# Differential-attention heads normed in pairs on VectorE, with four output buffers and outputs turned three tasks later

### What does this kernel compute?

```python
A_HEADS = 4;  A_V = 128;  BLOCK = 128          # 256 tokens: two blocks
def rms_norm(x, g):
    y = x * lax.rsqrt(jnp.mean(x * x, axis=-1, keepdims=True) + EPS)
    return y * g
def hybrid_mixer(h, ...):
    proj = h @ w_in                             # q, k, v of A, B, C, forget gate, merge gates
    oa = diff_attention(qa, ka, va, lam, rel_bias)     # softmax(..) - lam * softmax(..), times v
    oa = (rms_norm(oa, subln_g) * (1.0 - lam_init)).reshape(B_, S, A_W)
    ob = dilated_attention(...)
    oc = forgetting_attention(...)
    merged = (gates[:, :, 0] * (oa @ w_br_a) + gates[:, :, 1] * (ob @ w_br_b)
              + gates[:, :, 2] * (oc @ w_br_c))
    return merged @ w_out
```

### What does the change do?

The squares' sums of two tasks go to two columns of `stat`, and after every second task of A VectorE makes both reciprocal roots at once (`newton`, three steps on two columns) and multiplies both outputs. GpSimd's part, with its two semaphores, goes. `o_tok` has four buffers, and the squares themselves go to a buffer of their own. A task's output is transposed three tasks later, and in the list behind the first fills of that task, ahead of turn_probs, in place of ahead of its scores. The operations of the forget gate stand three tasks later. At the end of the mixer a unit of the merge stands between the last transposes. The sign of the gain `subg` is turned, to go with `newton`, which starts from a negative value.

```diff
--- before.py
+++ after.py
@@ -154,27 +154,25 @@
                  (14, qk(8) + merge(0, 1)), (16, qk(9) + merge(1, 0)), (18, merge(1, 1))):
         fills[t], fills[t + 1] = f[:len(f) // 2], f[len(f) // 2:]
 
-    fills[6] = fills[6][:2] + [("forget", None, {})] + fills[6][2:]
-    fills[7] = fills[7][:2] + [("forget_turn", None, {})] + fills[7][2:]
-    fills[8] = fills[8][:2] + [("cumsum", None, {})] + fills[8][2:]
+    fills[9] = fills[9][:2] + [("forget", None, {})] + fills[9][2:]
+    fills[10] = fills[10][:2] + [("forget_turn", None, {})] + fills[10][2:]
+    fills[11] = fills[11][:2] + [("cumsum", None, {})] + fills[11][2:]
     ops = qk(0) + va
     for t in range(20):
         f = fills[t]
         cut = max(1, len(f) - 1 - (len(f) > 3))
-        if t > 1:
-            ops += [("turn_out", None, dict(t=t - 2))]
         ops += [("scores", None, dict(t=t))]
         ops += [("weigh", None, dict(t=t))]
         if t:
             ops += [("finish", None, dict(t=t - 1))]
 
-        ops += f[:cut] + [("turn_probs", None, dict(t=t))]
-        if t:
-            ops += [("norm_out", None, dict(t=t - 1))]
+        ops += f[:cut] + [("turn_out", None, dict(t=t - 3))] * (t > 2) + [("turn_probs", None, dict(t=t))]
+        if t in (2, 4, 6, 8):
+            ops += [("norm_out", None, dict(t=t - 2))]
         ops += f[cut:] + [("values", None, dict(t=t))]
     final = merge(2, 0) + merge(2, 1)
-    ops += [("turn_out", None, dict(t=18))] + final[:1]
-    ops += [("finish", None, dict(t=19)), ("turn_out", None, dict(t=19))] + final[1:]
+    ops += [("turn_out", None, dict(t=17))] + final[:1] + [("turn_out", None, dict(t=18)), ("finish", None, dict(t=19))]
+    ops += final[1:2] + [("turn_out", None, dict(t=19))] + final[2:]
     ops += [("turn_merged", None, {})]
     for n in range(2):
         ops += wide("out", w_out, KB, n * 512, 512, n=n)
@@ -418,6 +416,7 @@
         wr_hi = place("wr_hi", [P, KB, NE], F32R)
         wr_lo = place("wr_lo", [P, KB, NE], F32R)
         stat = place("stat", [P, 64])
+        sub_junk = place("sub_junk", [P, 2 * HD])
         lf = place("lf", [P, NT, C_HEADS])
         lf_t = place("lf_t", [P, 3, NT, C_HEADS])
         ft = place("ft", [NE, S])
@@ -438,7 +437,7 @@
         arena3 = at[0]
         prob = place("prob", [P, 2, 3 * S])
         prob_t = place("prob_t", [P, 2, 3 * S])
-        o_tok = place("o_tok", [P, 2, P])
+        o_tok = place("o_tok", [P, 4, P])
         ot_hi = place("ot_hi", [P, OW, S], F32R)
         ot_lo = place("ot_lo", [P, OW, S], F32R)
 
@@ -565,8 +564,6 @@
         o_taken = sem("o_taken")
         o_normed = sem("o_normed")
         sub_sum = sem("sub_sum")
-        sub_rstd = sem("sub_rstd")
-        pool_step = sem("pool_step")
         out_turned = sem("out_turned")
         ot_high = sem("ot_high")
         x_ready = sem("x_ready")
@@ -659,16 +656,6 @@
                 return 2 * A_HEADS + 3 * (2 * (pair - 4) + half)
             return N_BIAS
 
-        def rstd(step, TS, y, h, t):
-
-
-            step(TS(y.bitcast(I32), h.bitcast(I32), -0.5, float(0x5F3759DF - (1 << 22)), ALU.mult, ALU.add))
-            for _ in range(2):
-                step(TS(t, y, y, h, ALU.mult, ALU.mult))
-                step(TS(y, t, 1.5, y, ALU.subtract, ALU.mult))
-            step(TS(t, y, y, h, ALU.mult, ALU.mult))
-            return TS(y, t, 1.5, y, ALU.subtract, ALU.mult)
-
         def tile_done(engine, i, unit, a):
 
             if i == 0:
@@ -821,21 +808,6 @@
                             pattern=[[-P, NT], [1, S]], channel_multiplier=-1).then_inc(consts_made, 1)
             mod_begin(0, 1, 0)
             mod_begin(0, 2, 1)
-            steps = [0]
-
-            def step(ins):
-
-                steps[0] += 1
-                ins.then_inc(pool_step, 1)
-                pool.wait_ge(pool_step, steps[0])
-
-            def sub_norms(l):
-
-                for t in range(2 * A_HEADS):
-                    pool.wait_ge(sub_sum, 8 * l + t + 1)
-                    h, y = stat[:, SS:SS + 1], stat[:, SR:SR + 1]
-                    step(g.tensor_scalar(h, h, 0.5 / (2 * HD), 0.5 * EPS, ALU.mult, ALU.add))
-                    rstd(step, g.tensor_scalar, y, h, stat[:, 26:27]).then_inc(sub_rstd, 1)
 
             with nc.allow_non_contiguous_dma(reason="gains as columns"):
                 for n, g_ in enumerate((norm_mix_g[0], norm_ffn_g[0], norm_mix_g[1], norm_ffn_g[1])):
@@ -847,11 +819,9 @@
                 pool.dma_start(wf[:, 1], w_in[1, :, FC:GC].rearrange("(kb p) n -> p kb n", p=P))\
                     .then_inc(late_landed, 16)
                 pool.dma_start(wr[:], w_router[0].rearrange("(kb p) n -> p kb n", p=P)).then_inc(late_landed, 16)
-            sub_norms(0)
             pool.wait_ge(x_ready, 8)
             mod_begin(1, 1, 3)
             mod_begin(1, 2, 4)
-            sub_norms(1)
 
             pool.wait_ge(misc_read, plan.part_ready[1, 2])
             for i in range(NT):
@@ -1408,7 +1378,7 @@
                             pe.wait_ge(o_normed, 8 * l + a["t"] + 1)
                         else:
                             pe.wait_ge(o_taken, a["n"] + 1)
-                        pe.transpose(ps[:, 7, 0:P], o_tok[:, a["t"] % 2, :], ident[:]).then_inc(out_turned, 1)
+                        pe.transpose(ps[:, 7, 0:P], o_tok[:, a["t"] % 4, :], ident[:]).then_inc(out_turned, 1)
                     elif kind == "turn_merged":
                         turn_merged(l)
                         sum_columns(2 * l + 1, 0)
@@ -1803,22 +1773,27 @@
 
                         pair, i = tasks[a["t"]]
                         RDEN = RDENS[a["t"] % 2]
-                        o = o_tok[:, a["t"] % 2, :]
+                        o = o_tok[:, a["t"] % 4, :]
                         dve.wait_ge(values_done, a["n"] + 1)
                         if pair < 4:
                             TS(o, ps[:, 6, 0:P], stat[:, RDEN:RDEN + 1], None, ALU.mult).then_inc(o_taken, 1)
                             dve.wait_ge(o_taken, a["n"] + 1)
-                            V.tensor_tensor_reduce(o_tok[:, (a["t"] + 1) % 2, :], o, o, 1.0, 0.0, ALU.mult, ALU.add,
-                                                   stat[:, SS:SS + 1]).then_inc(sub_sum, 1)
+                            V.tensor_tensor_reduce(sub_junk[:], o, o, 1.0, 0.0, ALU.mult, ALU.add,
+                                                   stat[:, SS + i:SS + i + 1]).then_inc(sub_sum, 1)
                         else:
                             for half in range(2):
                                 cols = slice(half * HD, (half + 1) * HD)
                                 ins = TS(o[:, cols], ps[:, 6, cols], stat[:, RDEN + half:RDEN + half + 1], None, ALU.mult)
                                 ins.then_inc(o_taken, 1) if half else step(ins)
-                    elif kind == "norm_out" and tasks[a["t"]][0] < 4:
-                        o = o_tok[:, a["t"] % 2, :]
-                        dve.wait_ge(sub_rstd, 8 * l + a["t"] + 1)
-                        STT(o, o, stat[:, SR:SR + 1], subg[:, l, :], ALU.mult, ALU.mult).then_inc(o_normed, 1)
+                    elif kind == "norm_out":
+
+                        y, h, t = [stat[:, c:c + NT] for c in (SR, SS, 26)]
+                        dve.wait_ge(sub_sum, 8 * l + a["t"] + 2)
+                        step(TS(h, h, 0.25 / HD, 0.5 * EPS, ALU.mult, ALU.add))
+                        newton(y, h, t)
+                        for i in range(NT):
+                            o = o_tok[:, (a["t"] + i) % 4, :]
+                            STT(o, o, stat[:, SR + i:SR + i + 1], subg[:, l, :], ALU.mult, ALU.mult).then_inc(o_normed, 1)
                     elif kind == "turn_out":
                         _, i = tasks[a["t"]]
                         dve.wait_ge(ot_high, a["n"] + 1)
@@ -2065,7 +2040,7 @@
                         V.tensor_tensor_reduce(lam_junk[:], lamv[:, l, 2 * k, :], lamv[:, l, 2 * k + 1, :], 1.0, 0.0,
                                                ALU.mult, ALU.add, lam_s[:, l, k:k + 1]).then_inc(lam_sum, 1)
                         dve.wait_ge(lam_sum, 2 * l + k + 1)
-                    step(TS(subg[:, l, :], subg[:, l, :], lam_init(l) - 1.0, None, ALU.mult))
+                    step(TS(subg[:, l, :], subg[:, l, :], 1.0 - lam_init(l), None, ALU.mult))
                 dve.wait_ge(lam_exp, 1)
                 for l in range(DEPTH):
                     step(TT(neg_lam[:, l:l + 1], lam_s[:, l, 3:4], lam_s[:, l, 2:3], ALU.subtract))
```

### What did one profiled run look like?

One profiled execution on the slowest core, in us unless ns is written; L12 is line 12 of the kernel. 1 busy time (PEld: TensorE's weight loads), 2 busy tenths in 40 slices (PEclk: granted clock), 3 DMA queues, 4 the chain that ended last, 5 costly groups with the idle time before them and its releaser, 6 DMA issues.

```text
span 2000.0 us, 30976 instructions
## 1 busy us (share of the span) xinstructions
PE 1884.7 (94%) x10098; PEld 1604.0 (80%) x10098; DVE 1533.5 (77%) x1905; ACT 1242.6 (62%) x1607; POOL 105.3 (5%) x165
## 2 busy tenths in 40 slices
PE   3889998999998899999799999999999999999996
PEld 3778986789997788877688888888888888888885
DVE  6765767655556755675699898999989999899998
ACT  2444543455555454444478787787878878788784
POOL 2232000000000430000100000000000000000000
PEclk8989999999999999999799999999999999999998
DMA  9875667556664854665399999998999989999993
GB/s 291 289 215 153 190 220 238 170 171 181 186 200 149 241 159 118 207 228 165 135 337 382 316 390 343 361 378 320 385 343 361 377 321 388 337 370 373 326 379 130
DMA packets 327332, 541.09 MB, mean 271 GB/s; under 512 B 20499, under 2 KB 140105, under 8 KB 327257
## 3 DMA queue, kind: packets, MB, share of 16 engines
q1 hardware_dynamic: 318354, 534.85, 77.8%
q10 hardware_dynamic: 8552, 5.15, 0.9%
q0 software_dynamic: 352, 0.12, 0.1%
HBM read 538.96 MB, written 1.09 MB: 270 GB/s over the span
## 4 chain that ended last, share of the span: by engine, by line
PE 84%; DVE 7%; issue 3%; POOL 2%; ACT 2%; DMA 1%; ACTq 0%; SPq 0%; DVEq 0%
PE ps L1198 25%; PE ps L1200 24%; PE ps L1199 24%; PE ps L1552 2%; DVE mod L1733 1%; PE ps L1402 1%; PE ps L1357 1%; PE ps L1529 1%; DVE w_lo L1723 1%; DMA raw<-in_w_mod 1%; POOL stat L667 1%; PE ps L1239 1%; PE ps L1377 1%; ACT w_hi L962 1%; DVE merged L1842 1%
## 5 line engine op out<-in xcount | busy, mean ns | idle before, releaser
L1944 DVE TENSOR_TENSOR e_lo<-e_raw,e_hi 128x1024 fp32r<-128x1024 f32 x672 | 786.4, 1219 | 29.0 <-ACT e_hi L1085 12.0
L1085 ACT ACTIVATE e_hi<-e_raw 128x1024 fp32r<-128x1024 f32 x672 | 704.5, 1062 | 160.4 <-PE ps L1200 160.3
L1198 PE MATMUL ps<-e_hi,xg_hi 128*128 128x512 f32 x896 | 355.0, 396 | 1.4 <-issue 1.4
L1200 PE MATMUL ps<-e_hi,xg_lo 128*128 128x512 f32 x896 | 349.9, 390 | 0.0
L1199 PE MATMUL ps<-e_lo,xg_hi 128*128 128x512 f32 x896 | 349.6, 390 | 0.0
L1723 DVE TENSOR_TENSOR w_lo<-raw,w_hi 128x1024 fp32r<-128x1024 f32 x184 | 219.6, 1199 | 104.7 <-ACT w_hi L962 100.8
L1198 PE MATMUL ps<-ht_hi,w_hi 128*128 128x256 f32 x864 | 250.8, 290 | 3.2 <-DVE ht_lo L1708 2.2
L1199 PE MATMUL ps<-ht_lo,w_hi 128*128 128x256 f32 x864 | 246.2, 285 | 0.0
L1200 PE MATMUL ps<-ht_hi,w_lo 128*128 128x256 f32 x864 | 246.1, 285 | 0.0
L962 ACT ACTIVATE w_hi<-raw 128x1024 fp32r<-128x1024 f32 x184 | 188.7, 1034 | 78.7 <-PE ps L1200 50.2
L1200 PEld LDWEIGHTS ps<-e_hi,xg_lo 128*128 128x128 f32 x896 | 168.6, 188 | 36.2
(11 more groups left out here) (231 smaller groups left out, 2385.7 us busy)
## 6 DMA issues: line engine op xcount, KB each, us to landing
e_raw<-in_w_exp_gate SPq DMA_DIRECT2D x224, 512.0 KB, 5.4
e_raw<-in_w_exp_up SPq DMA_DIRECT2D x224, 512.0 KB, 6.0
e_raw<-in_w_exp_down SPq DMA_DIRECT2D x224, 512.0 KB, 5.3
raw<-in_w_in SPq DMA_DIRECT2D x136, 512.0 KB, 5.1
raw<-in_w_mod SPq DMA_DIRECT2D x96, 512.0 KB, 5.2
raw<-in_w_ff_gate SPq DMA_DIRECT2D x22, 512.0 KB, 4.7
raw<-in_w_ff_up SPq DMA_DIRECT2D x22, 512.0 KB, 4.0
raw<-in_w_ff_down SPq DMA_DIRECT2D x22, 512.0 KB, 4.4
```

Of the source, the lines that this page charges most:

```text
L1085: A(e_hi[:, hl, :], e_raw[:, slot, :], copy).then_inc(e_high, 1)
L1198: mm(dst, lhs[0], rhs[0], start=start, stop=False)
L1200: return mm(dst, lhs[1], rhs[0], start=False, stop=stop)
L1944: TT(e_lo[:, k % HE, :], e_raw[:, k % RE, :], e_hi[:, k % HE, :].bitcast(F32), ALU.subtract)\
```

### How long did it take before?

| | |
|---|---|
| time, median of 3 (range) | 2000.57 us (2000.51 to 2001.59) |
| profiled execution: time, span | 2001.92 us, 2000.0 us |
| busy, whole span | TensorE 1884.7 us (94%), VectorE 1533.5 us (77%), ScalarE 1242.6 us (62%), GpSimd 105.3 us (5%) |
| branch A of layer 0, 60 to 190 us | TensorE 115.8, VectorE 79.3, ScalarE 59.5, GpSimd 39.9 us busy |
| branch A of layer 1, 640 to 745 us | TensorE 95.5, VectorE 70.0, ScalarE 52.0, GpSimd 38.4 us busy |
| weights of `w_in`, one unit | 512 KB, 5.1 us from issue to landing |

### What did the forecast say?

In branch A TensorE has most of the work and idles for a head's norm. 15.7 + 4 + 5 - 9 gives about 15 us less: 1986 us, range 1977 to 1996.

### Faster or slower?

Faster: a run takes 0.9% less time than it did.

The kernel with the change takes 1982.94 us (median of 6 runs, 1980.48 to 1986.72), beside 2000.59 us for the kernel before in the same session: a ratio of 0.991 with a 95% interval of 0.990 to 0.992, or 17.7 us less. The profiled execution has a span of 1980.5 us, 19.5 us less than before.

The account below looks back on a forecast made before the run.

Parts of the forecast that it names:

- The 15.7 us of waits for the normed output: Branch A, both layers: TensorE's six waits for a head's norm, 15.7 us, should go with one task more until the transpose.
- Some 4 of the 5.8 us at the mixers' ends: Last outputs of a mixer, transposed right after scaling: some 4 of 5.8 us go, one unit of the merge standing between.
- The clock should give 5 us: Stretches of branch A with long waits: granted clock 0.83 against 1.00 without, so 5 us in all, an estimate.
- 9 us should turn into other waits: Transposes amid the fills: VectorE waits there for TensorE and ScalarE before the low parts of weights, 9 us against the gain.
- Eight chains on VectorE, 17 us in all: Branch A: one chain for two outputs, about 2.1 us, eight times, 17 us of VectorE's time, little of it reaching TensorE.
- The rival: Tasks of B and C: moved transpose holds VectorE up, 40 tasks lose 0.7 us each, 2004 us; chance of slower 0.06.

### Why was the prediction right, and what it left out?

The prediction was 1986 us with a range of 1977 to 1996 us; the kernel takes 1982.94 us, ratio 0.991 (0.990 to 0.992). The main cause is that the transposes of the outputs stand later in TensorE's order, so that it no longer comes to one before its output is ready. Before, it waited 15.7 us over six waits for the norm of a head, 5.8 us over two for the last outputs of a mixer, and 5.7 us over two at the first product of branch B, where the norm of an earlier task had held up VectorE. With the transposes moved three tasks late, and the forget gate and the mixer's end reordered with them, but every norm still on GpSimd, the kernel took 1982.49 us beside 2001.88 us (0.9903): all of the gain. With the norms on VectorE and nothing moved it took 2007.85 us (1.0026, 1.0015 to 1.0038), 0.3% slower. So the change of engine added nothing that these runs can tell.

- **The 15.7 us of waits for the normed output should go, with one task more until the transpose.** The amount is right: no such wait is left. What takes them away is more the place inside the task than the third task. Moved by half a task alone, behind the first fills, with two buffers and GpSimd's norm, no such wait was left. With the transposes three tasks late but ahead of the scores, and the norms in pairs, 8.6 us of them were left. Nor does the time follow the wait: the move by half a task alone gained 6.7 us (1994.93 us, 0.9970), as 7.8 us of waits for the copies of the values came in its place.
- **Some 4 of the 5.8 us at the mixers' ends should go.** Right: 2.3 us are left, 3.5 went.
- **The clock should give 5 us.** Right: the same 10098 products took 4.4 us less. In branch A of layer 0 the granted clock rose from 0.92 to 0.97, in layer 1 from 0.97 to 1.00.
- **9 us should turn into other waits, as VectorE waits for TensorE and ScalarE at the transposes amid the fills.** The size is right by luck, as the way is another. Three terms removed, 15.7 + 3.5 + 5.7, and the clock's 4.4 make 29.3 us, and the span fell by 19.5 us, so 9.8 us came back. The largest part of it is 5.7 us in which TensorE waits for ScalarE's copies of the values (`vals`). VectorE's waits for ScalarE at the transposed outputs, which should have grown, fell from 36.3 to 7.8 us; its waits for TensorE's next scores grew from 14.9 to 43.6 us, and in those it is TensorE that is behind. With the transposes put back ahead of the scores, still three tasks late, the copies of the values were no longer waited for, but the 8.6 us of waits for the normed outputs came, and the time could not be told from the change's, 1984.41 us (0.9914, 0.9898 to 0.9931).
- **Eight chains on VectorE, 17 us in all, should hardly reach TensorE, as VectorE has idled behind GpSimd there.** Right in the sum. One way by which VectorE's work for a norm does reach TensorE is in the trace: VectorE makes a pair's norm from 97.69 to 100.5 us, the biases of the next scores come behind it, ScalarE's exponentials behind those, the copies of the values behind these, and TensorE waits 2.16 us for them. It is no price of the new engine: with GpSimd's norms and the same late transposes VectorE came late to the same biases because it waited for GpSimd, and TensorE's waits for the values were 7.9 us in place of 5.7. The way in the kernel with the change:

```profile
97.69 0.16 DVE L1792 TENSOR_SCALAR stat<-stat 128x2 f32<-128x2 f32 x1
...
99.86 0.61 DVE L1796 SCALAR_TENSOR_TENSOR o_tok<-o_tok,stat,subg 128x128 f32<-128x128 f32 x2
100.39 1.22 DVE L1693 TENSOR_TENSOR w_lo<-raw,w_hi 128x1024 fp32r<-128x1024 f32 x1
101.52 0.42 DVE L1749 CUSTOM_DVE_ANT_0 prob<-ps,bias 128x256 f32<-128x256 f32 x1
101.98 0.51 ACT L978 ACTIVATE prob<-prob,stat 128x256 f32<-128x256 f32 x1 [2.85 <-DVE stat L1749]
102.98 1.06 ACT L952 ACTIVATE vals<-ps 128x512 f32<-128x512 f32 x2
103.70 0.36 PE L1168 MATMUL ps<-ht_hi,w_hi 128*128 128x256 f32 x1 [2.16 <-ACT vals L952]
```

  These are lines of the kernel with the change, by time, of three engines. VectorE's busy time grew by 12.2 us for 88 more operations; the forecast's 17 us are 88 times 0.19 us from one start to the next, gaps included.
- **Left out: 5.7 us at the first product of branch B.** The waits put it down to ScalarE's copy of the keys. Followed back, ScalarE had waited for VectorE at the forget gate, and VectorE for GpSimd's norm of task 6, one of the last of branch A. With the norm on VectorE and nothing moved the wait stayed, 5.2 us, as VectorE's own chain stood ahead of the forget gate. The forecast put this term at nothing, and no other term was as far off; it is more than the 3 us by which the measured time lies under the forecast.
- **The rival: the moved transposes hold VectorE up in every task, 0.7 us in each of 40, and the kernel takes 2004 us.** It did not come: from task 13 to task 17 of layer 0 the lead over the kernel before grows from 12.1 to 13.1 us, and none is lost.

Two things stay open. One is how the gain over the move by half a task alone (1994.93 us) divides: of the 11.6 us between the two spans the waits give 3.5 us to the new end of the mixer, 4.2 us to the first product of branch B and 2.1 us to the values, but the third task, the end and the forget gate were not tried one by one. The other is the worth of the pairing: with one norm at a time the kernel took 1985.61 us (0.9920, 0.9903 to 0.9936), which can't be told from the change. The moved forget gate shows no worth beside the pairs: put back, the kernel took 1984.88 us (0.9912, 0.9895 to 0.9928). Whether it is worth something with GpSimd's norms, where the 4.2 us at the first product of branch B stayed when it was not moved, was not tried by itself.

### What carries over to other kernels?

Here a chain of small operations on a side engine cost by when its result was due, and a chain of 2.1 us in place of 7.6 us gained nothing: so first look where the reader stands in the order of the bound engine, and move that. A shorter chain on an engine that comes to it later ends no sooner. And when a wait goes, follow the other waits of the stage back by two or three engines, since some of them have the same root under another name, and some of the removed time comes back by way of the engines that shared it.

### What did the runs show of the hardware?

GpSimd's operations on one column of numbers took up to seven times as long while VectorE worked on wide tiles. The kernel before, GpSimd and then VectorE by time, while VectorE is busy and, in the last lines, while it waits for 3.11 us:

```profile
96.80 1.11 POOL L665 TENSOR_SCALAR stat<-stat 128x1 int32<-128x1 int32 x1
98.01 2.31 POOL L667 TENSOR_SCALAR stat<-stat 128x1 f32<-128x1 f32 x1
...
96.58 2.47 DVE L1733 SCALAR_TENSOR_TENSOR mod<-raw,cs,mod 128x1024 f32<-128x1024 f32 x2
98.97 1.22 DVE L1723 TENSOR_TENSOR w_lo<-raw,w_hi 128x1024 fp32r<-128x1024 f32 x1
...
108.61 0.19 POOL L837 TENSOR_SCALAR stat<-stat 128x1 f32<-128x1 f32 x1 [5.40 <-DVE stat L1811]
108.88 0.19 POOL L665 TENSOR_SCALAR stat<-stat 128x1 int32<-128x1 int32 x1
109.18 0.34 POOL L667 TENSOR_SCALAR stat<-stat 128x1 f32<-128x1 f32 x1
...
111.29 0.29 POOL L670 TENSOR_SCALAR stat<-stat 128x1 f32<-128x1 f32 x1
...
111.63 1.22 DVE L1723 TENSOR_TENSOR w_lo<-raw,w_hi 128x1024 fp32r<-128x1024 f32 x1 [3.11 <-ACT w_hi L962]
```

L667 took 2.31 us, ending at 100.32 us just behind VectorE's 98.97 + 1.22 = 100.19 us, and 0.34 us in the second case; the whole chain took 7.6 us against 111.58 - 108.61 = 3.0 us. The Trainium skill, SBUF — State Buffer, section "Who interferes with whom", says that the pair of ports which VectorE shares with GpSimd is an exclusive lock, and that a VectorE instruction with two inputs in SBUF contends with a GpSimd instruction that reads SBUF. The trace agrees: VectorE's instructions here have two such inputs (`raw` and `mod`, `raw` and `w_hi`), GpSimd's read `stat`, and the one of 2.31 us ends 0.13 us behind VectorE's. VectorE itself was not slowed: its low parts of weights (128x1024) took 1222 ns on average before, and 1222 ns after, with GpSimd's chains gone.
